# Input columns through ScalarE's DMA queue, weights through SyncE's, in an eight-core decoder trunk

## The chip, the cores and the metric

One Trainium2 chip, all 8 of its cores. Each core runs the same program on its own share of the input. The time is the device time of the slowest core, in microseconds (us); of several executions the median is given.

## The reference, cut to what matters

One inference step of a two-layer decoder trunk. Layer 0 normalises the input, projects it with one large matrix whose columns are split into a short gated convolution and a sliding-window attention, projects the two results back, and adds them to the input; an MLP with a squared ReLU follows. Layer 1 does the same with a pooling mixer in place of convolution and attention.

```python
h = rmsnorm(x, norm_mix[0])
z = h @ w_in_even[0]                        # conv input and gates, q, k, v
y = conv(z), attention(z, sinks)            # masks: window of 128, learned sink per head
x = x + concat(y) @ w_out_even[0]
x = x + square(relu(rmsnorm(x, norm_mlp[0]) @ w_up[0])) @ w_down[0]
x = x + pool_mix(rmsnorm(x, norm_mix[1]))
x = x + square(relu(rmsnorm(x, norm_mlp[1]) @ w_up[1])) @ w_down[1]
```

Everything is 32-bit. The weights are some 80 MB and every core reads all of them; a core has 128 prompt tokens of its own, the 128 before them and a few more.

## The kernel before, in words

Activations lie with channels on partitions: `xT` (called `residual` in the profile) holds 8 groups of 128 channels by 276 tokens, `acts` the same scaled by the norm's gain. TensorE multiplies tiles of 128 by 128 weights with them. The norm's factor is applied to the products later, so the first products can begin as soon as a channel group has been scaled.

**The weight stream.** All weights lie in memory in the order of their use, as blocks of 8 tiles (512 KB); two blocks are a chunk (1024 KB). Ten chunks have room in `w_raw`. SyncE's queue (SP) issues every transfer: blocks 0 to 3 in halves of 256 KB (`first_half`, semaphores `half_in`), blocks 4 and 5 whole (`first_block`, each behind a wait for TensorE's `block_done`), and from chunk 3 on whole chunks (line 365). A chunk below the tenth is issued when as many blocks are done as its number says (line 362). Between the first halves SP also issues the gains (`params`, line 341) and the input in four pairs of channel groups, `x_in[0]` to `x_in[3]` (lines 342 and 346, 276 KB each). The order is: half 0, gains, pair 0, half 1, pair 1, halves 2 and 3, pair 2, halves 4 and 5, pair 3, halves 6 and 7.

**The first products.** TensorE first runs 33 matmuls on a scratch tile (`warm_up`, line 658). Then block `b` of the first four multiplies channel groups `2b` and `2b+1` with four column groups (`first_products`, line 405): it needs pair `b` of the input, scaled, and halves `2b` and `2b+1` of the weights. ScalarE scales the even group of a pair (`scale_x`, line 737), VectorE the odd one (line 1266), and both square and add them up for the norm. After block 3 one mean over the squares follows (line 423), and then the other input blocks, the attention and the rest.

**ScalarE's order** at the start: it loads its function table (line 873), waits for the gains, and then for each pair waits for `x_in`, scales and squares it (lines 876 to 879).

**Masks and sinks** of the softmax are issued by SP right ahead of chunk 6 (lines 352 to 354). VectorE uses them after the scores, which TensorE makes after block 8 (lines 998 and 1003). Ahead of chunks 5 and 7 SP issues other small inputs.

Of the kernel before, what the change touches and what calls it, by code (L numbers as in the profile page):

```python
# [137 lines left out]
def trunk_program(nc, ins, outs):  # L138
    with ExitStack() as ctx:
        def sem(name):  # L140
            return ctx.enter_context(nc.semaphore(name))
# [3 lines left out]
        def place(name, shape, dtype=F32, at=None):  # L145
            size = 2 if dtype == BF16 else 4
            for s in shape[1:]:
                size *= s
            if at is None:
                at = where[0]  # L150
                where[0] = (at + size + 31) // 32 * 32
                assert where[0] <= nc.sbuf_usable_end, (name, where[0])
            return nc.alloc_sbuf_tensor_at(name, shape, dtype, offset=at)
# [3 lines left out]
        xT = place("residual", [P, KC, NX])  # L157
# [79 lines left out]
        x_in = [sem(f"x_in{i}") for i in range(4)]  # L237
# [40 lines left out]
        def gain(col):  # L278
            return prm[:, col:col + 1]
# [4 lines left out]
        def raw_block(b):  # L284
            return w_raw[:, (b // CB) % RAW_SLOTS, (b % CB) * BW:(b % CB + 1) * BW]
# [39 lines left out]
        @block.sync  # L325
        def _(sp):

            stream = ins["stream"]

            def first_block(b):  # L330
                sp.dma_start(raw_block(b), stream[b // CB, :, b % CB * BW:(b % CB + 1) * BW]).then_inc(first_in[b], 16)

            def first_half(i):
                b, cols = i // 2, slice(BW // 2 * (i % 2), BW // 2 * (i % 2 + 1))
                sp.dma_start(raw_block(b)[:, cols], stream[b // CB, :, b % CB * BW:(b % CB + 1) * BW][:, cols])\  # L335
                    .then_inc(half_in[i], 16)

            for i in range(4):
                first_half(2 * i)
                if i == 0:  # L340
                    sp.dma_start(prm[:, 0:G_ALL], ins["params"]).then_inc(params_in, 16)
                    sp.dma_start(xT[:, 0:2, :], ins["x_cols"][:, 0:2, :]).then_inc(x_in[0], 16)
                first_half(2 * i + 1)
                if i < 3:
                    k = slice(2 * i + 2, 2 * i + 4)
                    sp.dma_start(xT[:, k, :], ins["x_cols"][:, k, :]).then_inc(x_in[i + 1], 16)  # L346
            for b in range(B_FIRST, CB * C_FIRST):
                sp.wait_ge(block_done, b - B_FIRST + 1)
                first_block(b)
            sp.dma_start(const[:, :], ins["const"]).then_inc(const_in, 16)  # L350
            for c in range(C_FIRST, CHUNKS):
                if c == 6:
                    sp.dma_start(masks[:, :], ins["masks"]).then_inc(masks_in, 16)
                    sp.dma_start(sinks[:, :], ins["sinks"]).then_inc(sinks_in, 16)
                if c == 5:
                    sp.dma_start(conv_old[:, :, :], ins["conv_state"]).then_inc(conv_state_in, 16)
                    sp.dma_start(k_cache[:, :], ins["k_cache"]).then_inc(caches_in, 16)
                    sp.dma_start(v_cache[:, :], ins["v_cache"]).then_inc(caches_in, 16)
                if c == 7:
                    sp.dma_start(pool_old[:, :, :], ins["pool_state"]).then_inc(pool_state_in, 16)  # L360
                if c < RAW_SLOTS:
                    sp.wait_ge(block_done, c)
                else:
                    sp.wait_ge(block_done, CB * (c - RAW_SLOTS + 1))
                sp.dma_start(w_raw[:, c % RAW_SLOTS, :], stream[c]).then_inc(raw_in[c % RAW_SLOTS], 16)


            for k, n in ((0, 2), (2, 2), (4, 2), (6, 1), (7, 1)):
                sp.wait_ge(y_ready, k + n)
                sp.dma_start(outs["y_cols"][:, k:k + n, :], xT[:, k:k + n, C_OWN:C_FAR]).then_inc(y_stored, 16)  # L370
            sp.wait_ge(y_stored, 80)
# [354 lines left out]
        def _(act):  # L726
# [8 lines left out]
            def scale_x(n, k, c0, width, col):  # L735

                return nc.scalar.activation(acts[:, k, c0:c0 + width], xT[:, k, c0:c0 + width], ACT.Copy, scale=gain(col + k))  # L737
# [124 lines left out]
            def pool_reads(g):  # L862
# [7 lines left out]
                                                scale=gain(G_SCALE + 2 * g + e))  # L870
                ins_.then_inc(z_read, 1)

            nc.scalar.preload_act_table_set("natural_log_exp_and_others")

            act.wait_ge(params_in, 16)
            for k in range(0, KC, 2):
                act.wait_ge(x_in[k // 2], 16)
                scale_x(0, k, 0, NX, G_MIX0).then_inc(scaled_even, 1)
                nc.scalar.activation(sq_x[:, k:k + 2, :], xT[:, k:k + 2, :], ACT.Square).then_inc(squared, 1)
            act.wait_ge(eps_ready, 1)  # L880

# [48 lines left out]
            for b in range(B_UP0, BLOCKS):  # L930
# [14 lines left out]
                i = b - B_UP0 - UP_SQUARES  # L945
# [508 lines left out]
```

## Time and profile before

| | us |
|---|---|
| median of 3 runs (lowest, highest) | 327.53 (327.21, 327.55) |
| the profiled execution | 327.6 |
| its span, slowest of 8 cores | 325.8 |
| spans of the 8 cores | 323.9 to 325.8 |
| outside the span | 1.8 |
| TensorE matmuls busy | 320.6 |
| VectorE busy | 96.0 |
| ScalarE busy | 78.7 |

The span goes from a core's first instruction to its last. The time is that of the slowest core, so a microsecond that only some cores lose counts in full if one of them is the slowest. Busy times of different engines overlap.

### The profile page before, as it was taken

What the parts mean: (1) busy time and instruction counts of PE and PEld (TensorE: products, weight loads), DVE (VectorE), ACT (ScalarE), POOL (GpSimd) and SP (SyncE); (2) the same over time, 40 slices, a digit from 0 to 9 for tenths busy, and PEclk for the clock granted to TensorE, in tenths of its full rate; (3) what the DMA queues carried; (4) which work ended last, traced back from release to release, by engine and by line L of the source; (5) the groups of instructions that cost most, each with busy time, mean ns of one, the idle gap of its engine ahead of it and who ended that gap; (6) DMA issues with size and microseconds to landing.
All of it is one profiled execution on the core that took longest, in us unless ns stands there. A gap on an engine that the chain in (4) does not pass through costs nothing.

```text
span 325.8 us, 5881 instructions; the slowest of 8 cores (323.9 to 325.8 us)
## 1 busy us (share of the span) xinstructions
PE 320.6 (98%) x2537; PEld 303.4 (93%) x2537; DVE 96.0 (29%) x244; ACT 78.7 (24%) x206; POOL 6.3 (2%) x19
## 2 busy tenths in 40 slices
PE   7999999999999999999999999999999999999997
PEld 5889897999999999975859999999999999999996
DVE  1322795311212222477733111773111110000000
ACT  2425262011212222466724111523111110000000
POOL 1000300100000000000000000000000000000000
PEclk9999999999999999999999999999999999999999
DMA  6999999997999999980698999997888889881000
GB/s 166 258 282 302 333 289 323 347 131 194 333 328 335 347 337 345 339 302 8 200 318 257 318 330 347 338 320 286 273 299 307 276 282 305 321 271 41 0 25 10
DMA packets 15370, 84.87 MB, mean 261 GB/s; under 512 B 2304, under 2 KB 3728, under 8 KB 5744
## 3 DMA queue, kind: packets, MB, share of 16 engines
q1 hardware_dynamic: 15072, 84.10, 80.9%
q0 software_dynamic: 272, 0.39, 0.4%
q8 instruction: 20, 0.33, 0.4%
q14 instruction: 6, 0.05, 0.1%
HBM read 83.72 MB, written 0.93 MB: 260 GB/s over the span
## 4 chain that ended last, share of the span: by engine, by line
PE 94%; DMA 3%; SPq 2%; issue 0%; DVE 0%
PE acc L405 81%; DMA w_raw<-in_stream 3%; PE acc L606 2%; PE acc L608 2%; PE acc L607 2%; PE acc L617 2%; SPq L335 1%; PE acc L486 1%; PE acc L526 1%; PE acc L512 1%; SPq L346 0%; PE acc L539 0%; PE acc L472 0%; PE acc L423 0%; PE acc L627 0%; PE acc L504 0%
## 5 line engine op out<-in xcount | busy, mean ns | idle before, releaser
L405 PE MATMUL acc<-acts,w_raw 128*128 128x147 f32 (+4 forms) x1312 | 164.7, 287 | 1.3 <-ACT acts L737 0.8
L405 PEld LDWEIGHTS acc<-acts,w_raw 128*128 128x128 f32 x1312 | 161.1, 190 | 5.1 <-issue 2.6
L405 PEld LDWEIGHTS acc<-hidden,w_raw 128*128 128x128 f32 x768 | 89.8, 191 | 0.8 <-issue 0.8
L405 PE MATMUL acc<-hidden,w_raw 128*128 128x132 f32 (+1 forms) x768 | 90.2, 281 | 0.0
L1143 DVE TENSOR_TENSOR w_lo<-w_raw,w_hi 128x512 fp32r<-128x512 f32 x32 | 21.3, 691 | 6.3 <-ACT w_hi L922 6.2
L912 ACT ACTIVATE hidden<-s_sb 128x294 f32<-128x294 f32 (+1 forms) x32 | 13.6, 427 | 36.7 <-DVE s_sb L1190 36.1
L922 ACT ACTIVATE w_hi<-w_raw 128x512 fp32r<-128x512 f32 x32 | 19.6, 629 | 5.1 <-PE acc L608 4.2
L1129 DVE TENSOR_SCALAR s_sb<-acc 128x294 f32<-128x294 f32 x16 | 7.4, 465 | 41.8 <-PE acc L405 41.8
L1349 DVE TENSOR_TENSOR residual<-residual,acc 128x132 f32<-128x132 f32 x8 | 2.3, 293 | 54.8 <-PE acc L405 54.8
L911 ACT ACTIVATE h_hi<-s_sb 128x256 fp32r<-128x256 f32 x16 | 6.7, 416 | 48.9 <-DVE s_sb L1129 48.9
L1190 DVE SCALAR_TENSOR_TENSOR s_sb<-acc,rs 128x264 f32<-128x264 f32 x14 | 6.1, 434 | 36.0 <-PE acc L405 35.9
L405 PE MATMUL acc<-mix,w_raw 128*128 128x147 f32 x128 | 16.2, 289 | 0.0
L405 PEld LDWEIGHTS acc<-mix,w_raw 128*128 128x128 f32 x128 | 16.1, 190 | 0.0
L737 ACT ACTIVATE acts<-residual,params 128x147 f32<-128x147 f32 (+2 forms) x20 | 7.8, 428 | 34.1 <-DVE residual L1102 18.2
L606 PE MATMUL acc<-w_hi,h_hi 128*128 128x512 f32 x32 | 12.9, 403 | 0.1
L608 PE MATMUL acc<-w_lo,h_hi 128*128 128x512 f32 x32 | 12.5, 391 | 0.0
L607 PE MATMUL acc<-w_hi,h_lo 128*128 128x512 f32 x32 | 12.5, 390 | 0.0
L606 PEld LDWEIGHTS acc<-w_hi,h_hi 128*128 128x128 f32 x32 | 6.0, 188 | 2.7 <-issue 1.6
L617 PE MATMUL acc<-w_raw,hidden 128*32 128x512 f32 x64 | 7.3, 595 | 0.0
L608 PEld LDWEIGHTS acc<-w_lo,h_hi 128*128 128x128 f32 x32 | 6.0, 188 | 1.3
L658 PE MATMUL acc<-busy 128*128 128x256 bf16 x33 | 5.7, 355 | 1.5 <-DVE busy L1243 1.5
L607 PEld LDWEIGHTS acc<-w_hi,h_lo 128*128 128x128 f32 x32 | 6.0, 188 | 1.1
(155 smaller groups left out, 150.0 us busy)
## 6 DMA issues: line engine op xcount, KB each, us to landing
w_raw<-in_stream SPq DMA_DIRECT2D x75, 1024.0 KB, 12.3
w_raw<-in_stream SPq DMA_DIRECT2D x8, 256.0 KB, 8.4
residual<-in_x_cols SPq DMA_DIRECT2D x4, 276.0 KB, 7.4
w_raw<-in_stream SPq DMA_DIRECT2D x2, 512.0 KB, 7.3
out_y_cols<-residual SPq DMA_DIRECT2D x3, 132.0 KB, 2.3
masks<-in_masks SPq DMA_DIRECT2D x1, 266.0 KB, 10.5
out_y_cols<-residual SPq DMA_DIRECT2D x2, 66.0 KB, 1.6
const<-in_const SPq DMA_DIRECT2D x1, 128.0 KB, 6.5
```

The costliest lines, as they stand in the source:

```text
L405: ins_ = nc.tensor.matmul(acc[:, bank, c0:c0 + n], w, x, start=first, stop=last)
L606: nc.tensor.matmul(own, h_hi[:, k, :], w_hi[:, k % SPLITS, :], start=k == 0, stop=False)
L607: nc.tensor.matmul(own, h_lo[:, k, :], w_hi[:, k % SPLITS, :], start=False, stop=False)
L608: nc.tensor.matmul(own, h_hi[:, k, :], w_lo[:, k % SPLITS, :], start=False, stop=k == NFF - 1)\
L617: ins_ = nc.tensor.matmul(acc[LAST * g:LAST * (g + 1), 6, :], hid[:, k, N_L0 - LAST:N_L0], raw, start=k0 == 0, stop=k0 == NFF - 4)
L737: return nc.scalar.activation(acts[:, k, c0:c0 + width], xT[:, k, c0:c0 + width], ACT.Copy, scale=gain(col + k))
L911: nc.scalar.activation(h_hi[:, 2 * p:2 * p + 2, :], s_sb[:, p % 2, :, 0:P], ACT.Square).then_inc(h_high, 1)
L912: nc.scalar.activation(hid[:, 2 * p:2 * p + 2, 0:n], s_sb[:, (h0 + p) % 2, :, 0:n], ACT.Square)\
L922: nc.scalar.activation(w_hi[:, k % SPLITS, :], raw_block(b)[:, 4 * P * (k % 2):4 * P * (k % 2 + 1)], ACT.Copy)\
L1129: nc.vector.tensor_scalar(s_sb[:, (h0 + p) % 2, :, 0:n], pair_out(PAIR_BANKS[pair0 + p], n), 0.0, None, ALU.max)\
L1143: nc.vector.tensor_tensor(w_lo[:, k % SPLITS, :], raw_block(b)[:, 4 * P * (k % 2):4 * P * (k % 2 + 1)], w_hi[:, k % SPLITS, :].bitcast(F32 ...
L1190: nc.vector.scalar_tensor_tensor(out=s, in0=out, scalar=0.0, in1=scale, op0=ALU.max, op1=ALU.mult)\
```

## The change

SP no longer issues the input. ScalarE issues pairs 0 and 1 on its own DMA queue ahead of its table load, pair 2 behind the scaling of pair 0, and pair 3 behind the scaling of pair 1. SP's order becomes half 0, gains, halves 1 to 7. Masks and sinks move from ahead of chunk 6 to ahead of chunk 4. Nothing that is computed changes.

```diff
                 first_half(2 * i)
                 if i == 0:
                     sp.dma_start(prm[:, 0:G_ALL], ins["params"]).then_inc(params_in, 16)
-                    sp.dma_start(xT[:, 0:2, :], ins["x_cols"][:, 0:2, :]).then_inc(x_in[0], 16)
                 first_half(2 * i + 1)
-                if i < 3:
-                    k = slice(2 * i + 2, 2 * i + 4)
-                    sp.dma_start(xT[:, k, :], ins["x_cols"][:, k, :]).then_inc(x_in[i + 1], 16)
...
             for c in range(C_FIRST, CHUNKS):
-                if c == 6:
+                if c == 4:
                     sp.dma_start(masks[:, :], ins["masks"]).then_inc(masks_in, 16)
                     sp.dma_start(sinks[:, :], ins["sinks"]).then_inc(sinks_in, 16)
...
+            def x_pair(i):
+                k = slice(2 * i, 2 * i + 2)
+                act.dma_start(xT[:, k, :], ins["x_cols"][:, k, :]).then_inc(x_in[i], 16)
+
+            x_pair(0)
+            x_pair(1)
             nc.scalar.preload_act_table_set("natural_log_exp_and_others")
 
             act.wait_ge(params_in, 16)
             for k in range(0, KC, 2):
                 act.wait_ge(x_in[k // 2], 16)
                 scale_x(0, k, 0, NX, G_MIX0).then_inc(scaled_even, 1)
+                if k < 4:
+                    x_pair(k // 2 + 2)
                 nc.scalar.activation(sq_x[:, k:k + 2, :], xT[:, k:k + 2, :], ACT.Square).then_inc(squared, 1)
```

## Rows read from the trace of the kernel before

**Rows 1.** The page's head.

```profile
span 325.8 us, 5881 instructions; the slowest of 8 cores (323.9 to 325.8 us)
```

**Rows 2.** Span and granted clock of three cores.

```profile
core 0: 325.8 us, clock 1.000
...
core 2: 325.8 us, clock 1.000
...
core 4: 323.9 us, clock 1.000
```

**Rows 3.** Chain that ended last, core 0: start, us, what.

```profile
6.92 10.41 DMA w_raw<-in_stream
...
20.98 4.03 PE acc L405 x32
...
30.96 2.00 PE acc L405 x16
```

**Rows 4.** The same chain of core 2.

```profile
3.06 8.56 DMA w_raw<-in_stream
11.66 8.87 PE acc L405 x48
...
21.00 4.03 PE acc L405 x32
```

**Rows 5.** The same chain of core 4.

```profile
1.49 5.67 PE acc L658 x33
7.16 11.47 PE acc L405 x64
...
19.10 4.03 PE acc L405 x32
```

**Rows 6.** Timeline, core 0: start, us, engine, line, operation; in brackets idle before.

```profile
0.73 1.28 ACT L873 ACT_TABLE_LOAD   x1 [0.73 <-PEq L1432]
...
1.64 0.42 SPq L342 DMA_DIRECT2D residual<-in_x_cols  x1
...
3.06 0.91 SPq L335 DMA_DIRECT2D w_raw<-in_stream  x2
4.00 0.45 SPq L346 DMA_DIRECT2D residual<-in_x_cols  x1
...
6.92 3.54 SPq L335 DMA_DIRECT2D w_raw<-in_stream  x2
...
7.29 0.53 ACT L737 ACTIVATE acts<-residual,params 128x276 f32<-128x276 f32 x1 [5.27 <-DMA residual<-in_x_cols]
...
7.96 8.97 PE L405 MATMUL acc<-acts,w_raw 128*128 128x276 f32 x48 [0.81 <-ACT acts L737]
```

**Rows 7.** Busy by stretch, core 2; the last two columns are DMA share and GB/s.

```profile
1.80:6.00 4.20, 4.20 (x24) 3.05 (x23) 0.15 (x1) 0.22 (x1) 0.00 (x0) 1.00 0.74 169
...
8.00:10.00 2.00, 2.00 (x11) 1.66 (x11) 0.72 (x2) 1.29 (x3) 0.00 (x0) 1.00 0.92 131
```

**Rows 8.** The same view, core 0.

```profile
1.80:6.00 4.20, 4.20 (x24) 3.08 (x23) 0.15 (x1) 0.22 (x1) 0.00 (x0) 1.00 0.85 187
```

**Rows 9.** DMA issues, core 0, at 0.74, 1.64, 4.00 and 20.54 us; last column us to landing.

```profile
w_raw<-in_stream SPq DMA_DIRECT2D x1, 256.0 KB, 3.5
...
residual<-in_x_cols SPq DMA_DIRECT2D x1, 276.0 KB, 5.6
...
residual<-in_x_cols SPq DMA_DIRECT2D x1, 276.0 KB, 8.5
...
w_raw<-in_stream SPq DMA_DIRECT2D x1, 1024.0 KB, 8.9
```

**Rows 10.** Timeline, core 0, SP's queue and VectorE around masks.

```profile
16.96 3.91 SPq L365 DMA_DIRECT2D w_raw<-in_stream  x2
...
23.45 0.88 SPq L353 DMA_DIRECT2D masks<-in_masks  x1
...
34.97 1.23 DVE L1003 TENSOR_TENSOR acc<-acc,masks 128x1024 f32<-128x1024 f32 x1 [0.66 <-PE acc L486]
```

## The prediction, made before the changed kernel was run

> **What bounds the kernel now.** I read the page's head first, then the spans of the cores, then the chain of work that ended last on several cores, and only then the start in detail. The head gives the span of the slowest core, 325.8 us [rows 1]; the profiled execution took 327.6, so 1.8 us lie outside the span and are taken as fixed. The spans differ between cores [rows 2], and the chains say where: block 4's first product (the row of 32 matmul records) starts at 20.98 on core 0, at 21.00 on core 2 and at 19.10 on core 4 [rows 3 to 5]. Span less that start is 304.8 on all three. From block 4 on every core runs the same unbroken TensorE chain; only the first 21 us can move the end. An edit in the start is worth what it takes off block 4's start on the slowest core, at most 1.9 us if all become like core 4.
>
> Core 4 shows what that floor is: the 33 warm-up matmuls end at 1.49 + 5.67 = 7.16, four blocks follow without a pause (11.47, so 2.87 a block), then 0.47 for the mean [rows 5]. Its input was there in time; the warm-up sets its start. So an earlier input alone can't go below 19.10.
>
> The slow cores lose their 1.9 us at two places. Core 0 begins its products at 7.96 instead of 7.16, because ScalarE starts scaling pair 0 only at 7.29, when it has landed [rows 6]: 0.80. Later it waits for half 6 of the weights, which lands at 6.92 + 10.41 = 17.33 [rows 3]; the rest, 1.1, goes there. Core 2 stands still in the same way before block 1: half 2 was issued at 3.06 and landed 8.56 later, at 11.62, and from 11.66 everything is unbroken [rows 4]. What a slow core needs is thus the weights sooner, not only the input.
>
> The DMA engines of core 2 moved 169 GB/s from 1.8 to 6.0 us, at a share of 0.74, and 131 from 8 to 10 at a share of 0.92 [rows 7]; core 0 had a share of 0.85 early on [rows 8]. Early there is some room in the engines, later there is none, though they move little.
>
> **The change part by part.**
>
> *Pair 0 and 1 leave SP.* SP's issue of pair 0 took 0.42, of pair 2 0.45 [rows 6]. Pair 0 goes out on ScalarE at about 0.73, where the table load now starts, instead of 1.64: 0.9 sooner. The weights move up as well: half 1 takes pair 0's slot at 1.64 and half 2 the next, some 0.95 ahead of its 3.06. Taken by itself, pair 0 landing 0.9 sooner (7.2 to 6.3, from issue at 1.64 plus 5.6 [rows 6, 9]) would bring the first product to the warm-up's end at 7.16 on core 0, but core 2 would still stand at 11.62. By this part alone the slowest core gains nothing.
>
> *Weights land sooner, by s.* Ahead of half 2 the same bytes must land as before (two halves, gains, two pairs), so s comes only from better use of the early stretch. From below: zero, if the engines move those bytes no faster whichever queue they come from. From above: 1.9, more than which no core can use. Two rows lie between. The idle share of the engines from 1.8 to 6.0 is 0.15 of 4.2 us on core 0, 0.63 us, and 0.26 on core 2, 1.1 us [rows 7, 8]; and the issues move up by 0.95. I take s = 0.8, between core 0's 0.63 and the 0.95.
>
> *Core by core with s = 0.8.* Core 0: half 6 at 16.53; block 4 started 20.98 - 17.33 = 3.65 behind it, so at 20.18. Its own work is there sooner (7.16 + 3 x 2.87 = 15.77), so the wait still decides. Core 2: half 2 at 10.82, 0.04 to the first product as before, 8.87 of products, 0.47 for the mean: 20.20. Both give 0.8. Span 325.0, time 327.6 - 0.8 = **326.8**. The profiled 327.6 lies 0.07 above the median of the runs, 327.53, which is less than the step I forecast.
>
> *ScalarE's own cost.* Two issues ahead of the table load move its end from 2.01 by some 0.9 to 2.9; ScalarE then waits for pair 0 until about 6.3 anyway. That wait is the cover, 3.4 us of it. The issues of pairs 2 and 3, 0.45 each at an empty queue, stand between scaling and squaring; queued behind them are the squares and the scaling of the next pair. Pair 1's scaling would have to end after 7.16 + 2.87 = 10.0 to touch block 1; pair 0's scaling, an issue, a square and its own scaling behind 6.4 end near 8.5. So nothing, unless an issue takes as long as SP's at a full queue: 3.54 for two, 1.8 each [rows 6].
>
> *Pairs 2 and 3 later.* Pair 2 went out at 4.00 and landed 8.5 later, behind a filled queue [rows 6, 9]. Now it goes out behind pair 0's scaling: 6.4 + 0.53 = 6.9. Block 2 starts at 10.86 + 2.87 = 13.7 on core 2, and scaling takes 0.53, so pair 2 may take 13.2 - 6.9 = 6.3 us. The bounds are 3.5 (half 0 in empty engines) and 8.5 [rows 9]. I take 5.6, pair 0's, since its queue is empty as pair 0's nearly was: just in time, cost zero. At 8.5 it would be late by 2.2.
>
> *Masks and sinks.* SP issues them, 0.88 for the masks, between the issues of chunks 3 and 4. Those two issues span 16.96 to 20.87, and in between SP waits for block 4 [rows 10]: that wait is the cover. Their 271 KB now stand ahead of chunk 4 instead of chunk 6; at 187 to 169 GB/s, the slow early rates, they take at most 1.6 us. Chunk 4 lands no later than 20.87 + 8.9 = 29.8, and block 8 needs it at 30.96 [rows 3, 9]. Part of the delay falls in before chunk 4 is issued, so I cost it at nothing; without that it would be up to 0.4. The masks' use at 34.97 followed the scores with 0.66 of idle time ahead of it that ended with the scores [rows 10], so an earlier landing gains nothing.
>
> **The rivals.**
>
> *No change: two queues, one set of engines.* If the early bytes come at the same pace, s is 0: half 2 lands at 11.6 on core 2 and block 4 starts at 21.00, whatever pair 0 does. Span 325.8, time 327.5 to 327.6. For it: at 131 GB/s with a share of 0.92 [rows 7] the engines were slow, not short of work. Against it: the 0.26 of idle share before 6 us. The Trainium skill ("DMA: Bandwidth & Descriptors", Issuing engines are not separate DMA queues) states this rule: transfers from SyncE and ScalarE end on the same 16 engines, and a second issuer saves only issue time. By that rule the time stays at about 327.5. No row here has two queues busy at once at the start, so the trace doesn't decide.
>
> *Full gain.* If both queues keep the engines filled, the early stretch gives more than 1.3 us, every core starts at 7.16 and none waits: block 4 at 19.1, span 323.9 to 324.1, time 325.8. For it: 169 GB/s at a share of 0.74 leaves room before 6 us [rows 7]. Against it: the slow stretch at 8 to 10 us is not one of idle engines.
>
> *Slower: pair 2 too late.* Its issue is tied to pair 0's landing, and the weights issued by then are ahead of it. At 8.5 us to landing it comes at 15.4, is scaled at 15.9, and block 2 starts 2.2 behind 13.7; with the 0.8 gained the time is 329.0. It decides from a landing time of 6.3 + 0.8 = 7.1 us on. For it: pairs 2 and 3 took 8.5 and more. Against it: that was behind half a dozen transfers on one queue, and ScalarE's queue is empty.
>
> **How the numbers follow.** A measurement here can tell some 0.2% from no change, 0.65 us. Forecast, a gain between 0.65 and 1.3: 0.32. Full gain, 1.3 to 1.9: 0.18. No change, within 0.65 either way: 0.31. Pair 2 late, over 0.65 slower: 0.19. So faster 0.50, same 0.31, slower 0.19. The likeliest case has 326.2 to 326.9 for itself. The range reaches down to the floor, 325.7, and up to 328.3, a late pair 2 in part: about 0.1 lies outside above and 0.05 below.
>
> **What would show it.** Right: block 4's start on the slowest core near 20.2, first products at about 7.16 on every core, half 2 of core 2's kind of core landing near 10.8, pair 2 landing less than 6.3 behind its issue. Wrong: first products at 7.16 but block 4 unmoved (the weights hold it); block 2 released by ScalarE's scaling (pair 2 late); ScalarE's issues of pairs 2 and 3 well over 0.5; or a wait for chunk 4 ahead of block 8.

## The result and the profile after

The changed kernel takes 330.56 us (median of 5, 329.53 to 331.92) beside 327.53 before: 1.0088 times the time before, 95% interval 1.0068 to 1.0109. The forecast was 326.8, faster. Ratios here and in the experiments leave out executions in which several cores ran at a lower clock throughout (350 us and more).

Spans and granted clocks of the profiled execution (326.3 to 328.8 on the eight cores):

```profile
core 3: 328.8 us, clock 0.995
core 4: 326.8 us, clock 1.000
...
core 6: 326.3 us, clock 1.000
```

Every core takes longer than the slowest did before (325.8), by 0.5 to 3.0; core 4, which had run through at 323.9 [rows 2], lost 2.9. No core is a quick one any more, and one, core 3, also shows a lower clock.

The chain of core 0 answers to [rows 3] (start, us, what; line 401 are the products, 733 the scaling on ScalarE):

```profile
1.18 5.76 DMA params<-in_params
...
6.96 8.04 DMA residual<-in_x_cols
...
15.03 0.53 ACT acts L733
...
15.70 5.97 PE acc L401 x32
21.67 0.47 PE acc L419 x2
```

It reads as two landings behind each other. The gains, issued at 1.18, land at 6.94; only then does ScalarE scale pair 0 and issue pair 2; pair 2 lands 8.04 later, at 15.0; it is scaled and block 2 starts at 15.70. Block 4's first product follows at 21.67 + 0.47 = 22.14, where it was at 20.98. TensorE was done with block 1 at 13.60. All eight cores have this chain: the gains land at 6.6 to 8.6, pair 2 lands 6.6 to 8.5 behind its issue, and block 2 starts right behind its scaling. TensorE is idle for 0.7 to 2.2 us ahead of block 2, and on cores 2, 5 and 7 for another 2.3 to 2.5 us ahead of block 0, where the gains are late.

Landing times of four early transfers of core 0, issued at 0.74 (pair 0 and half 0), 1.18 (gains) and 6.96 (pair 2); KB, and us from issue to landing (answers to [rows 9]):

```profile
residual<-in_x_cols ACTq DMA_DIRECT2D x1, 276.0 KB, 6.0
w_raw<-in_stream SPq DMA_DIRECT2D x1, 256.0 KB, 5.8
...
params<-in_params SPq DMA_DIRECT2D x1, 27.0 KB, 5.8
...
residual<-in_x_cols ACTq DMA_DIRECT2D x1, 276.0 KB, 8.0
```

Half 0 landed 3.5 behind its issue before; now half 0, the gains and pair 0 all land together, at 6.5 to 7.0. Pair 0 gained 0.5 on this core (7.2 to 6.74), and it is of no use until the gains are there. The early stretch moves no more than before (busy by stretch, cores 0 and 2; the last two columns are DMA share and GB/s; 0.85 and 187 in [rows 8], 0.74 and 169 in [rows 7]):

```profile
1.80:6.00 4.20, 4.20 (x27) 3.22 (x26) 0.00 (x0) 1.15 (x1) 0.00 (x0) 1.00 0.85 190
...
1.80:6.00 4.20, 4.20 (x26) 3.15 (x25) 0.00 (x0) 1.15 (x1) 0.00 (x0) 1.00 0.88 149
```

The mean over the eight cores is 176 GB/s, where it was 186.

And where was pair 2 between 6.96 and 15.0? SyncE had issued its seven remaining halves by 6.75, so pair 2 was issued after all of them. The queues of core 0 in two stretches, 8.5 to 10.5 and 10.5 to 14 us (packets, MB, share; q1 is SyncE's, q10 ScalarE's):

```profile
q1 hardware_dynamic: 426, 0.78, 105.8%
...
q1 hardware_dynamic: 166, 0.29, 51.5%
q10 hardware_dynamic: 191, 0.39, 41.3%
```

In the first of them ScalarE's queue has no row: pairs 2 and 3 were issued at 6.96 and 7.57, and no packet of theirs moved while SyncE's queue took 0.78 MB. The first packet of pair 2 moved at 10.65, 3.7 behind its issue (3.3 to 4.1 on the eight cores). From there both queues moved together, and pair 2 landed behind half 6 and ahead of half 7, the last, on every core.

The last part is core 3's. Block 2 waits for pair 2 there as well (busy by stretch: PE, PEld, DVE, ACT, POOL, granted clock, DMA share, GB/s):

```profile
14.00:16.00 2.00, 0.14 (x1) 0.17 (x2) 0.72 (x2) 0.81 (x2) 0.00 (x0) 1.00 0.95 334
16.00:18.00 2.00, 2.00 (x8) 1.56 (x9) 1.33 (x4) 1.26 (x3) 0.00 (x0) 0.81 0.76 297
18.00:20.00 2.00, 2.00 (x9) 1.88 (x8) 1.17 (x3) 0.09 (x1) 0.00 (x0) 0.50 0.07 18
20.00:22.00 2.00, 2.00 (x9) 1.70 (x9) 0.00 (x0) 0.00 (x0) 0.00 (x0) 0.83 0.00 0
```

TensorE is idle but for 0.14 us from 14 to 16, and behind that its granted clock falls to 0.50, which is 1.2 of 2.4 GHz. By the chain of core 3 blocks 2 and 3 then take

```profile
15.86 7.65 PE acc L401 x32
```

instead of 5.97 on core 0: 1.7 more, on the core that sets the time. In four of the five executions one or two cores show 0.995, and there the slowest core is at 328.6 to 330.1; in the fifth, with no such core, it is at 327.8. Of the 76 executions of the kernel before beside the experiments, one had such a core (332.60); in the profile before, TensorE's waits behind the warm-up were 0.8 at most. The Trainium skill ("TensorE: Matmul & The Clock Gate", What's actually happening) states that the clock is gated by how busy the array has been. Core 3's rows agree, 0.50 behind the idle stretch and 1.00 again from 21 us. But such a wait does not always end so: core 0 idled 2.10 ahead of block 2 and core 7 2.51 ahead of block 0, both at 1.00 throughout. In the profiles of all these runs the clock fell to 0.50 behind waits of 1.98 to 2.86 us and held behind others of up to 2.97; what parts them no run shows.

### The profile page after: what moved, and what is told of

It reads as the page before. It is cut to its first block, busy times and chain, and to the rows that moved or that the text cites. A ratio compares the mean times of both kernels' runs of the same rounds, so it can differ in the third digit from the quotient of the medians.

```text
span 328.8 us, 5881 instructions; the slowest of 8 cores (326.3 to 328.8 us)
## 1 busy us (share of the span) xinstructions
PE 322.6 (98%) x2537; PEld 305.0 (93%) x2537; DVE 95.7 (29%) x244; ACT 78.8 (24%) x206; POOL 6.1 (2%) x19
## 4 chain that ended last, share of the span: by engine, by line
PE 94%; DMA 4%; ACT 0%; issue 0%; SPq 0%; DVE 0%
PE acc L401 82%; DMA residual<-in_x_cols 3%; PE acc L602 2%; PE acc L603 2%; PE acc L604 2%; PE acc L613 2%; DMA params<-in_params 2%; PE acc L482 1%; PE acc L522 1%; PE acc L508 1%; PE acc L535 0%; PE acc L468 0%; PE acc L419 0%; PE acc L623 0%; PE acc L500 0%; ACT acts L733 0%
## 5 line engine op out<-in xcount | busy, mean ns | idle before, releaser
L654 PE MATMUL acc<-busy 128*128 128x256 bf16 x33 | 6.5, 388 | 1.5 <-DVE busy L1247 1.5
L654 PEld LDWEIGHTS acc<-busy 128*128 128x128 bf16 x33 | 4.5, 139 | 3.2 <-DVE busy L1247 1.5
```

The lines of the kernel that those rows point to most:

```text
L654: nc.tensor.matmul(acc[:, 7, 0:2 * W], busy[:, 0:P], busy[:, :], start=True, stop=True)
```

## The experiments

Theory A: transfers are here served about in the order in which they were issued, whichever queue they are on, and those issued at the same time on two queues land together, at the time of the last. Then the loss is pair 2 behind seven halves, and the gains with pair 0. Rivals: B, ScalarE's queue is starved as such; C, the late gains are all of it; G, added to A, the falling clock is a part of its own.

**All input at the start** (e1_all4_act).

```diff
-            x_pair(0)
-            x_pair(1)
+            for i in range(4):
+                x_pair(i)
...
-                if k < 4:
-                    x_pair(k // 2 + 2)
```

> All four input pairs are issued by ScalarE at its start, ahead of the table load; pairs 2 and 3 no longer wait for the scaling. Theory A, the loss is that pair 2 is issued behind seven weight halves and is served in the order of issue: pair 2 is issued near 1.7 us instead of 7 and lands near 10 instead of 15, block 2 is not held by ScalarE's scaling on any core, and the time comes down from 330.6 to 327.5 to 328.5 (the weights, now behind all of the input, hold the slow cores a little longer than in the kernel before). Theory B, ScalarE's queue gets little of the engines while SyncE's is full: pair 2 still lands near 14 to 15 and the time stays near 330.5. Theory C, two busy queues make the late gains the loss: first products stay at 7.6 to 9.3 and the time stays above 329.

330.31, ratio 1.0072 (1.0049 to 1.0095). Pair 2 is in time (on core 0 scaled at 11.0), and no core waits for it any more: B falls. But the time lies 1.8 us above A's range. The wait has moved to the start, as the chain of core 1 shows, where 64 products run through behind it:

```profile
9.47 11.92 PE acc L401 x64
```

With more input sharing the engines the gains landed up to 7.6 behind their issue, and TensorE was idle for up to 2.85 us ahead of block 0; four cores also waited 0.4 to 0.9 for half 2, now behind all of the input. In three of four executions a core's clock fell (330.20 to 330.45); the fourth took 328.82.

**Pairs 2 and 3 back on SyncE's queue** (e2_x01_act), at their old place; pairs 0 and 1 and the masks as in the change.

```diff
                 first_half(2 * i + 1)
+                if i in (1, 2):
+                    k = slice(2 * i + 2, 2 * i + 4)
+                    sp.dma_start(xT[:, k, :], ins["x_cols"][:, k, :]).then_inc(x_in[i + 1], 16)
...
-                if k < 4:
-                    x_pair(k // 2 + 2)
```

> Pairs 0 and 1 go through ScalarE's queue as in the change, pairs 2 and 3 through SyncE's at their old place behind halves 3 and 5; masks as in the change. Theory A (order of issue decides): pair 2 lands near 11 to 13 as in the kernel before, block 2 isn't held by it, and only the late gains remain, which delay the first product by up to 1.4 us on some cores: 327.5 to 328.9. Theory B (ScalarE's queue is starved): the same for pairs 2 and 3, so this run does not part A and B, but the loss from pair 2 must be gone in both. Theory C (the late gains or two busy queues are the loss): the time stays at 329.5 to 331.

328.73, ratio 1.0033 (1.0012 to 1.0054), as A said: pair 2 lands 6.9 behind its issue at 5.4 on core 0 and holds nobody; what is left comes from the late gains (on core 0 they land at 9.0 and the first product starts at 9.72). It also tells against C: the gains are as late as in the change, and most of the loss is gone. In two of the seven executions a core's clock fell (329.96 and 329.98); the others took 328.01 to 328.76.

**One queue, pairs 2 and 3 last** (e6_x23_last). The kernel before, with these two pairs moved behind half 7 on SyncE's own queue.

```diff
                 first_half(2 * i + 1)
-                if i < 3:
-                    k = slice(2 * i + 2, 2 * i + 4)
+                for j in {0: (1,), 3: (2, 3)}.get(i, ()):
+                    k = slice(2 * j, 2 * j + 2)
...
```

> The kernel before with one queue; pairs 0 and 1 at their place, pairs 2 and 3 moved behind all eight weight halves. Theory A (the order of issue decides, whichever queue): pair 2 lands at 14 to 16, block 2 is held by ScalarE's scaling on most cores as in the change, with the first product as early as in the kernel before, and the time is 329 to 331. Theory B (a second queue is what delays pair 2): with one queue it lands earlier than in the change, by 13 to 14, and the time is below 329.

331.26, ratio 1.0117 (1.0094 to 1.014), 0.3 above A's range. This is the change's fault without a second queue; the chain of core 0:

```profile
7.02 6.91 DMA residual<-in_x_cols
```

On the other cores pair 2 lands at 14.3 to 16.3. So the lateness needs no second queue. From issue to landing it takes 6.9 to 8.1 on the eight cores, 6.6 to 8.5 in the change and 6.0 to 9.1 before: what differs is the issue, at 4.0 before and at 6.2 to 8.6 in these two. No run issues pair 2 as late with fewer halves ahead of it, so a late issue and the place behind seven halves are not told apart by time. On cores 2 and 7 the clock falls behind the wait too (7.35 for blocks 2 and 3 on core 2), and on one core or more in each of the four executions.

**The gains first** (e3_prm_first): the change, with the gains as SyncE's first transfer.

> As the change, but the gains are the first transfer of SyncE's queue, ahead of half 0. Theory A: the gains land near 4 us; scaling then waits for pair 0 at 6.5 to 7.5; pair 2 is issued 0.2 to 1.4 sooner but still behind all halves, lands near 14.5 to 15, and the time stays within 0.6 of the change's 330.6. Theory C (late gains): the first product starts at 7.2 to 7.8 on all cores and the time comes down to 327.5 to 328.5.

330.25, ratio 1.0067 (1.0046 to 1.0088). The time is where A put it, but not by A's road. The gains land at 3.3 to 4, pair 0 at 3.6 to 4.2, pair 2 is issued near 4 and is in time; now half 0, issued together with pair 1, is the late one. Core 4:

```profile
1.19 8.68 DMA w_raw<-in_stream
...
9.91 11.73 PE acc L400 x64
```

With early gains the loss is nearly the same. That alone does not refute C, whose first products at 7.2 to 7.8 on all cores did not come about; e2 does. On four cores half 0 held block 0 for 2.0 to 2.9 us, and in five of the seven executions a core's clock fell (330.12 to 330.46; the other two 328.32 and 328.88). In the change, e1, e2 and this run the last of what the first product needs lands at 6.6 to 9.9.

**Masks alone** (e4_masks_only): the kernel before with masks and sinks ahead of chunk 4.

> The kernel before with masks and sinks moved ahead of chunk 4 and nothing else changed. My working cost this at nothing: 327.5, within 0.65. The rival is that their 271 KB hold up chunk 4: a wait of TensorE for the weights ahead of block 8, and up to 0.9 us more.

327.74, ratio 1.0003 (0.9993 to 1.0013): nothing, as costed.

**One transfer alone on ScalarE's queue.** Three kernels, each the kernel before with a single move: the gains there (e7_prm_act); pair 0 there with the gains first on SyncE's queue (e8_x0_act); pair 0 there with the gains left behind half 0 (e11_x0_act_prm2, again as e15_x0_prm2_again). In each the line that issues the transfer moves, as here for pair 0; in e8 the line of the gains moves up too.

```diff
+            act.dma_start(xT[:, 0:2, :], ins["x_cols"][:, 0:2, :]).then_inc(x_in[0], 16)
             nc.scalar.preload_act_table_set("natural_log_exp_and_others")
```

> The kernel before, but the gains are issued by ScalarE at its start; the input stays on SyncE's queue and moves up by one issue, 0.47 us. If what is issued at one time on two queues lands together, at the time of the last, the gains land near 5 to 6 instead of 4.4, still ahead of pair 0, and nothing is lost: 327.0 to 327.9. If small packets on a second queue are held up as in the change (near 7 or later), first products start up to 1 us later and the time is 328 to 329.

> The kernel before, but the gains are SyncE's first transfer and pair 0 alone goes out on ScalarE's queue at its start; everything else stays in SyncE's old order. If the order of issue decides and early transfers on two queues land together, pair 0 lands near 4 to 6.5, half 0 near 6 to 7, and all cores start at the warm-up's end; the weights come as before and still hold the slow cores: 327.0 to 327.7. If the second queue itself holds up the weights, half 0 lands at 8 to 9 as it did with the gains first in the change, and the time is 328 to 330.

> The kernel before with one part of the change alone: pair 0 goes out on ScalarE's queue, the gains stay behind half 0 on SyncE's queue, and pair 1 and all else keep SyncE's order. If sharing the engines with pair 0 is enough to make the gains late, they land at 6 to 7.5 as in the change, the first products start 0.3 to 1 later than in the kernel before, and the time is 327.8 to 328.6. If it takes pair 1 on the second queue as well, the gains land by 5.5 and the time is 327.2 to 327.7.

> The kernel before with pair 0 alone on ScalarE's queue and the gains behind half 0, timed again, since all but one run of it were disturbed. Its profile showed the gains landing 6.1 to 7.1 after their issue and first products at 8.0 to 8.9 on most cores, so I expect 327.8 to 328.6, a ratio of 1.001 to 1.004; the same kernel with the gains first gave 1.000.

The gains on ScalarE's queue: 328.10, ratio 1.0024 (1.0014 to 1.0033), slower, against the first expectation. Pair 0, though issued 0.47 sooner, landed at 8.5 on core 0 instead of 7.2, and later than before on six of the eight cores. Pair 0 there with the gains first: 327.50, 0.9997 (0.9987 to 1.0007), no change. With the gains behind half 0: e11 has a single execution to go by, 329.63, above its range and too little for a ratio; e15 gave 328.23, 1.0015 (0.9996 to 1.0034), not clear of no change by itself. Its profile shows the step: the gains land 5.7 to 6.7 behind their issue on all cores, and all eight wait for them. With the gains first (landing 2.4 to 3.2 behind the issue) none does. So one transfer on the second queue is enough to hold back the small one behind half 0.

**Filling TensorE's wait.** The change again (e13_change_again), and with matmuls on the scratch tile between blocks 1 and 2: 8 and 3 more warm-ups (e5_after_fill), 20 and 10 more (e9_after_fill20), 14 and no more (e14_after_fill14).

```diff
-            def warm_up():
+            def warm_up(n):
...
             for b in range(BLOCKS):
+                if b == 2:
+                    warm_up(14)
```

> As the change, with idle time of TensorE filled: 3 more warm-up matmuls at the start and 8 of them (1.4 us) between block 1 and block 2. The data come no sooner. Theory G (part of the loss is TensorE's granted clock falling to half after the wait ahead of block 2, on one or two cores of most runs, which costs that core about 1.7 us more): the granted clock stays at 1.000 on all cores and the time comes down from 330.6 to 328.7 to 329.4, what the wait alone costs on the slowest core. Rival (the wait is all of it): the time stays at 330 or above, or rises by the filling.

> As the run with 8 filling matmuls, which took 0.87 us there and not the 1.4 expected, but with 20 of them (2.2 us) between blocks 1 and 2 and 10 more warm-up matmuls at the start, so that hardly any wait of TensorE is left ahead of block 2. Theory G (clock): no core shows a mean granted clock of 0.995 in any run, the 32 products of blocks 2 and 3 take 5.9 to 6.0 us on every core, and the time is 329.0 to 330.0 although the filling itself may push the latest core back by up to 0.9. Rival: cores with 0.995 remain and the time is 330.5 or more.

> The change itself, unedited, as the control for the filled one on the same chip. Ratio near 1.009 as in its first comparison; in most runs one or two cores at a mean granted clock of 0.995, and these are the slowest cores of their run; in runs without such a core the slowest span is 327.8 to 328.4.

> The change with 14 filling matmuls (some 1.5 us) between blocks 1 and 2 and the warm-up as it was. Theory G (the falling clock is part of the loss): fewer cores at 0.995 than in the control, and a time 0.5 to 1.3 us under it, since the filling lies inside the wait for pair 2 on nearly all cores. Rival (the wait is all): the same time as the control or more, whatever the clock does.

The 8 took 0.87 us, less than expected, and left a core at 0.995 in one of four executions: 329.97, ratio 1.0072 (1.0048 to 1.0095), above the range and not settled. The 20 left one in two of ten, but themselves took 2.18 and pushed the latest core's block 2 to 18.31: 331.09, above its range, ratio 1.0066 (1.003 to 1.0103). The pair run on one chip: the change 1.0092 (1.0069 to 1.0115), with a core at 0.995 or less in six of nine executions, and with 14 filled 1.0063 (1.0041 to 1.0084), with none in six. Core 1 of the filled one:

```profile
13.98 1.53 PE acc L654 x14
15.51 5.74 PE acc L401 x32
```

The data came no sooner, TensorE did more work, and the medians differ by 0.69 us (330.46 and 329.77). The two intervals overlap, so the filling does not show a gain in time. It does show the clock: over the three fillings 3 of 20 executions have such a core, over the two runs of the change 10 of 14. The filling was not free: on five of the eight cores block 2 started right behind it, with pair 2 already scaled (on core 0 pair 2 had landed at 14.17, and the filling ended at 16.22).

What the fall costs shows best within the change's own executions: the four without such a core took 329.53 to 330.31, the ten with one 330.13 to 332.58. So the late data alone lose some 2 us, and where the clock falls some 1.3 more (medians 329.7 and 330.9). Later data in the same executions may have a part in the second figure; on core 3 of the profile the fall itself took 1.7.

**A shorter warm-up.** Pair 0 on ScalarE's queue and 28 warm-ups instead of 33 (e10_x0_act_w28), and the kernel before with 28 (e12_before_w28).

> The run with pair 0 alone on ScalarE's queue and the gains first, with 28 warm-up matmuls instead of 33. In that run four of eight cores began their products at the warm-up's end, at 7.9 to 8.1, because the warm-up took up to 6.6 us. If the warm-up's end is what holds those cores, they begin 0.5 sooner and the time falls by 0.2 to 0.5, to 326.9 to 327.3. If the data's landing holds the slowest core anyway, the time stays at 327.4 to 327.6. If the shorter warm-up leaves a wait that lets the granted clock fall, one core shows 0.995 and the time rises to 328.5 or more.

> The kernel before with 28 warm-up matmuls instead of 33 and nothing else changed, as the control of the run with pair 0 on ScalarE's queue and 28. Slow cores of the kernel before wait for pair 0 and for the weights, so I expect no gain: 327.3 to 327.7; if the longer wait lets the granted clock fall on a core, 328.5 to 329.

0.9986 (0.9953 to 1.002) and 1.001 (0.9961 to 1.0059): neither tells anything from no change. In e10 a core's clock fell in four of nine executions, as its third case says; these took 328.72 to 329.36, the other five 327.66 to 328.37. In e12 it fell in two of five (329.46 and 330.01). No version beat the kernel before.

## Why the prediction was wrong

**What bounds the kernel: right.** Only the start moved the end: span less block 4's start is 326.9 - 22.14 = 304.8 on core 0, and 304.8 on core 3, as before. That floor was set by one core, though; see the last section.

Core 0's wait for half 6 was read too large, though. It is 0.45 and not 1.1 (7.96 + 8.97 = 16.93 [rows 6], to 17.38); the rest was lost within the blocks.

**Pair 0 sooner: wrong on most cores.** It came 0.5 sooner instead of 0.9 on core 0, 0.2 sooner on core 3, and 0.6 to 2.3 later on five cores. It was worth nothing, as said, but for a reason that was missed: the gains. I moved the weights up by two issues and never asked when the gains land. They keep their issue time and land at 6.9 on core 0, where they had landed at 4.4 (6.6 to 8.6 on the eight cores, 4.4 to 5.9 before), because pairs 0 and 1 now share the engines with half 0 ahead of them. The first product needs both.

**Weights sooner by s = 0.8: wrong.** I took the idle share of the engines before 6 us as room. On core 2, whose idle share gave the larger figure, the share did rise, from 0.74 to 0.88, and the rate fell, from 169 to 149 GB/s; on core 0 it was 190 instead of 187. The pace was no higher, so s was its lower bound, zero. Half 2 did land sooner on core 2, at 10.47 and near the 10.8 forecast; but block 0 started at 9.24 there, 1.4 later than before, so it won nothing. On four other cores half 2 landed later than before. The Trainium skill ("DMA: Bandwidth & Descriptors", Issuing engines are not separate DMA queues) states the rival's rule, that a second issuer saves only issue time. For the rate the trace agrees: 176 GB/s in the mean of the cores with two issuers, 186 with one.

**Pairs 2 and 3 later at no cost: wrong, and the step that decides.** I took 5.6 us to landing, because ScalarE's queue would be empty. It was 8.0 on core 0, 6.6 to 8.5 on the eight cores, and issued no sooner than the gains' landing. The sign that I gave, block 2 released by ScalarE's scaling, came true on all eight. An empty queue was no short cut: no packet of pair 2 moved for 3.3 to 4.1 us behind its issue, while SyncE's queue moved halves issued before it, and one queue with the same order loses as much (e6). The slower rival named this place and gave 329.0 for a landing time of 8.5; I held its chance at 0.19. It was right in place and short in size, since it took the other 0.8 for gained and left out the clock. Without that 0.8 it gives 329.8, where the executions without a falling clock lie (329.53 to 330.31). That this fits is in part luck: on cores 2, 5 and 7 more time went at the late gains than ahead of block 2, and the rival does not have that wait.

**The fall of the clock: not foreseen.** The rival's wait of 2.2 us ahead of block 2 was priced as 2.2. The fall came on one to three cores of most executions (10 of 14), cost core 3 of the profile 1.7 more, and the time is that of the slowest of eight. Between the change's executions with such a core and those without one lie some 1.3 us.

**Masks and sinks, ScalarE's own issues: right.** 1.0003, and 0.33 to 0.34 for the issues of pairs 2 and 3 on core 0. The issue of pair 2 began with the scaling, at 6.96, not behind it.

The sum of it, from separate runs: gains and pairs 0 and 1 some 0.3% (e2, with a clock that fell in two of seven executions), the place of pairs 2 and 3 with the clock that falls behind it the other 0.5 to 0.6%. These do not add up strictly: taking either away made the other's wait longer or shorter (e1, e3).

## What to carry to other kernels

Moving transfers to a second queue changed here what landed first, and not how much landed: write down all early transfers in the order of issue over both queues, and check each one that a first instruction needs, the small ones above all. A transfer whose issue is tied to an earlier landing went here behind everything that the other queue could issue in the meantime. And price a wait of TensorE of some two microseconds at the start by the slowest core, with and without a fall of the clock.

## What the runs showed that was not expected

Twenty-seven KB, 216 bytes to a partition, moved to an empty queue, made the whole kernel slower by 0.24% (e7): on core 0 the 276 KB beside them landed 1.3 us later. Half 0 landed later too, at 5.4 to 7.8 on the eight cores instead of 4.2 to 5.5. Why so little data does that no run shows.

The warm-up is not of one length. In the kernel before, the chains of cores 1 and 3 begin

```profile
1.49 6.41 PE acc L658 x33
...
1.49 6.60 PE acc L658 x33
```

where core 4 took 5.67 [rows 5], so on those cores the warm-up itself ended at 7.9 and 8.1. The floor of 7.16 in the prediction holds for some cores only, and part of the 1.9 us that it left to be gained was never there.
